# The first MLP's up-projection blocks cast into the buffers that TensorE reads, instead of through staging and memory

## What was changed

Blocks 0 and 1 of up are cast once into the two staging buffers, and TensorE reads them there for group 0; blocks 2 to 7 are cast into the ring, as those of down and gate are, when a slot comes free. All eight are copied to memory from where they lie. The first five casts (two of out, three of up) are issued ahead of the loop. A later cast stands two weight pieces behind the last piece of the block whose slot it takes. The x of the third group is loaded at up piece 9 of group 0. The nominal times of the order are changed too (two examples are shown).

```diff
-    "dn0": 190.0, "ds0": 6.0, "x30": 243.0, "gt0": 252.5, "gs0": 1.65, "s1": 240.0, "period": 136.0, "us": 1.36,
+    "dn0": 190.0, "ds0": 6.0, "x30": 243.0, "gt0": 252.0, "gs0": 2.15, "s1": 240.0, "period": 128.0, "us": 1.36,
...
-    for j in range(8):
-        o += [(T["cv0"] + T["cv"] * j, ("cv", 0, j)), (T["cv0"] + T["cv"] * j + T["cw"], ("cw", 0, j))]
+    o += [(T["cw"] + 5 * j, ("cw", 0, j)) for j in range(2)]
...
     def is_cast(ev):
 
-        return ev[1] == 0 and ev[0] != "up"
+        return ev[1] == 0
...
-    blocks = [(k, g, b // 4) for k, g, b in ORDER if k in ("out", "up", "down", "gate") and b % 4 == 0]
+    blocks = [(k, g, b // 4) for k, g, b in ORDER
+              if k in ("out", "up", "down", "gate") and b % 4 == 0 and (k, g, b // 8) != ("up", 0, 0)]
...
                 elif kind == "up":                                  # TensorE
-                    buf = ring_wait(("up", g, i // 4))
+                    if g == 0 and i < 8:
+                        buf = stage[i // 4]
+                        e.wait_ge(d_stage[i // 4].sem, 16)
+                    else:
+                        buf = ring_wait(("up", g, i // 4))
...
+            def cast(j):                                            # GpSimd
+
+                k, _, b = blocks[j]
+                e.dma_start(out=ring[j % NRING][:].rearrange("p (c n) -> p c n", c=2),
+                            in_=cast_src(k, b)).then_inc(d_cast[j % NRING].sem, 16)
+
+            for j in range(2):
+                cast(j)
+            for b in range(2):
+                e.dma_start(out=stage[b][:].rearrange("p (c n) -> p c n", c=2),
+                            in_=cast_src("up", b)).then_inc(d_stage[b].sem, 16)
+            cast(2)
+
+            seq = [p for p in ORDER if p[0] in ("out", "up", "down", "gate")]
+            casts = {}
+            for j in range(NRING, len(blocks)):
+                if is_cast(blocks[j]):
+                    k, g, b = blocks[j - NRING]
+                    casts.setdefault(seq[seq.index((k, g, 4 * b + 3)) + 2], []).append(j)
             for kind, g, i in ORDER:
...
-                if kind == "cv":
-                    if i >= 2:
-                        e.wait_ge(d_cv["up", i - 2].sem, 16)
-                    e.dma_start(out=stage[i % 2][:].rearrange("p (c n) -> p c n", c=2),
-                                in_=cast_src("up", i)).then_inc(d_stage[i % 2].sem, 16)
+                for j in casts.get((kind, g, i), []):
+                    slot_free(e, j)
+                    cast(j)
...
                 if kind == "cw":                                    # SyncE
-                    e.wait_ge(d_stage[i % 2].sem, d_stage[i % 2].at[i])
-                    e.dma_start(out=scr["up"][i, :, :], in_=stage[i % 2][:]).then_inc(d_cv["up", i].sem, 16)
-                    if i == 7:
-                        e.wait_ge(d_cv["up", 7].sem, 16)
-                        load_x(2)
+                    e.wait_ge(d_stage[i].sem, 16)
+                    e.dma_start(out=scr["up"][i, :, :], in_=stage[i][:]).then_inc(d_cv["up", i].sem, 16)
+                elif (kind, g, i) == ("up", 0, 9):
+                    e.wait_ge(s_up.sem, s_up.at[0, 7])
+                    e.wait_ge(d_cv["up", 1].sem, 16)
+                    load_x(2)
```

More of the change, by code:

```diff
@@ L93 @@
 PACE = {
[3 rows of a table removed]
-    "ps": 53.0, "pa": 57.0, "pv_step": 6.07, "cmP": 50.5, "ctP": 54.3, "cmA": 70.0, "ctA": 72.3, "out": 73.0,
-    "out_step": 1.18, "oe": 77.6, "m2": 94.5, "m3": 95.0, "m3_step": 2.0, "m4": 97.6, "m5": 114.0, "m6": 116.5,
[3 rows of a table added]
+    "ps": 53.0, "pa": 53.0, "pv_step": 6.98, "cmP": 50.5, "ctP": 57.3, "cmA": 70.0, "ctA": 71.3, "out": 74.0,
+    "out_step": 1.18, "oe": 77.6, "m2": 93.5, "m3": 95.0, "m3_step": 2.0, "m4": 98.6, "m5": 113.5, "m6": 115.5,
 }
 PACE0 = {
[3 rows of a table removed]
-    "ps": 55.0, "pa": 55.0, "pv_step": 3.85, "cmP": 50.5, "ctP": 53.3, "cmA": 67.5, "ctA": 66.3, "out": 71.0,
-    "out_step": 1.27, "oe": 72.6, "m2": 84.5, "m3": 86.0, "m3_step": 1.7, "m4": 88.6, "m5": 108.0, "m6": 111.0,
[3 rows of a table added]
+    "ps": 55.0, "pa": 56.0, "pv_step": 3.85, "cmP": 50.5, "ctP": 53.3, "cmA": 67.5, "ctA": 66.3, "out": 71.0,
+    "out_step": 1.27, "oe": 73.6, "m2": 84.5, "m3": 86.0, "m3_step": 1.7, "m4": 89.6, "m5": 108.0, "m6": 111.0,
 }
 TIME = {
-    "a1": 70.0, "f1": 1.02, "a2": 140.0, "f2": 1.0, "a": 32.5, "f": 1.09, "cv": 10.35, "cv0": 23.0, "cw": 9.0,
-    "esk": 14.0, "pwp": 19.0, "wpl": 111.5, "wpp": 226.0, "so": 158.0, "old": 286.5, "up0": 124.0, "us0": 1.73,
[4 rows of a table removed]
[5 rows of a table added]
 }
@@ L333, in build_nc @@
               for i in range(NRING)]
-    d_stage = [signal("d_stage%d" % i, list(range(i, 8, 2)), 16) for i in range(2)]
+    d_stage = [signal("d_stage%d" % i, ["in"], 16) for i in range(2)]
     d_pe = signal("d_pe", list(range(NG)), 16)
@@ L1119, in _ @@
                     if (g, i) == (0, 16):
-                        e.wait_ge(d_cv["up", 6].sem, 16)
+                        e.wait_ge(d_cv["up", 0].sem, 16)
                     h = hr[n % 3][:, 0:M]
@@ L1160, in _ @@
             e.dma_start(out=vsT[:].rearrange("p b d -> p (b d)"), in_=sv_t[:, :]).then_inc(d_c["vsT"].sem, 16)
-            ncast = 0
+            def cast(j):
[14 more added lines that the diff above has]
+                    casts.setdefault(seq[seq.index((k, g, 4 * b + 3)) + 2], []).append(j)
             for kind, g, i in ORDER:
                 M = NR[g]
[L1164 to L1173, removed]
-                if kind == "cv":
-                    if i >= 2:
-                        e.wait_ge(d_cv["up", i - 2].sem, 16)
-                    e.dma_start(out=stage[i % 2][:].rearrange("p (c n) -> p c n", c=2),
-                                in_=cast_src("up", i)).then_inc(d_stage[i % 2].sem, 16)
-                elif kind == "wpl":
+                for j in casts.get((kind, g, i), []):
+                    slot_free(e, j)
+                    cast(j)
+                if kind == "wpl":
                     e.dma_start(out=wp[:].rearrange("p k n -> p (k n)"), in_=w_ple[:, :]).then_inc(d_c["wp"].sem, 16)
```

## The computation

```python
def trunk_layer(x, ...):                      # 16384 prompt rows and 128 x 8 sample rows of 1024, f32
    h = rmsnorm(x, g_pre_mix)
    proj = h @ w_in                           # 1024 x 1280: q, k, v, u
    attn = window attention (128 back, sinks) of q, k, v
    pooled = pool_mix(u_ext, pos, pool_w, pool_scale)
    mix = concat(rmsnorm(attn), rmsnorm(pooled)) @ w_out        # 1024 x 1024
    x = x + rmsnorm(mix, g_post_mix)
    hf = rmsnorm(x, g_pre_mlp)
    ff = square(relu(hf @ w_up)) @ w_down     # 1024 x 4096, 4096 x 1024
    x = x + rmsnorm(ff, g_post_mlp)
    gate = sigmoid(x @ w_ple_gate + b_ple_gate)
    return x + gate * (pe @ w_ple), ...       # new keys, values and pooling inputs too
```

## Where the time went without the edit

| | |
|---|---|
| time, median of 3 runs | 1020.85 us |
| profiled execution's own time | 1019.11 us |
| its span on the slowest core (all cores) | 1017.5 us (997.2 to 1017.5) |
| granted TensorE clock of that core | 0.914 |
| busy: TensorE matmul / VectorE / ScalarE / GpSimd | 825.9 / 485.4 / 405.1 / 420.4 us |
| DMA queues: hardware / software (casts) | 148.09 / 35.98 MB, 42.6% / 18.7% of 16 engines |
| cast of an up block to staging, median to landing | 15.0 us |
| store of an up block to memory, median to landing | 6.7 us |

### Profiler output for the unedited kernel

The page is one execution under the profiler, slowest core; times in us unless marked ns, Lnnn a source line. Parts: engine busy times, 40 slices in busy tenths (PEclk is TensorE's granted clock), DMA queues, the critical chain, the costliest instruction groups (busy, mean ns, idle before and its releaser), DMA issues.

```text
span 1017.5 us, 17300 instructions; the slowest of 8 cores (997.2 to 1017.5 us)
## 1 busy us (share of the span) xinstructions
PE 825.9 (81%) x5134; PEld 478.5 (47%) x5134; DVE 485.4 (48%) x876; ACT 405.1 (40%) x845; POOL 420.4 (41%) x471
## 2 busy tenths in 40 slices
PE   0714656997767789997999998999988999989955
PEld 0412332663535455644555544555544666545623
DVE  3724368799503616634567534765463630522031
ACT  2213325635422424165542365541546531433132
POOL 6003554458237422156742247730538601422144
PEclk9955775997987989999999999999999999989977
DMA  8997996468689879334854345753335655546521
GB/s 156 207 197 177 245 227 186 166 181 190 161 188 257 229 224 292 120 124 145 280 188 145 123 148 168 249 189 125 132 125 174 234 202 207 204 159 205 207 83 62
DMA packets 29576, 185.17 MB, mean 182 GB/s; under 512 B 4624, under 2 KB 5904, under 8 KB 9616
## 3 DMA queue, kind: packets, MB, share of 16 engines
q1 hardware_dynamic: 21808, 148.09, 42.6%
q0 software_dynamic: 7680, 35.98, 18.7%
HBM read 180.20 MB, written 32.90 MB: 209 GB/s over the span
## 4 chain that ended last, share of the span: by engine, by line
PE 50%; DMA 20%; DVE 10%; issue 8%; POOL 6%; ACT 4%; POOLq 0%; DVEq 0%; ACTq 0%; SPq 0%
PE ps L695 21%; PE ps L680 13%; DMA stage<-w_up 7%; PE ps L660 4%; DMA scr_up<-stage 4%; PE ps L706 3%; DMA ring<-w_down 3%; PE ps L513 3%; DVE h1T L1123 2%; POOL ff L1219 2%; DMA scr_gate<-ring 2%; PE ps L521 2%; POOL accX L1148 1%; DMA scr_dn<-ring 1%; DVE rot L1110 1%
## 5 line engine op out<-in xcount | busy, mean ns | idle before, releaser
L695 PE MATMUL ps<-h1T,ring 128*128 128x384 bf16 (+1 forms) x1536 | 254.5, 323 | 16.4 <-DMA ring<-w_down 14.9
L680 PE MATMUL ps<-rot,ring 128*128 128x384 bf16 (+1 forms) x1536 | 251.5, 323 | 11.0 <-DMA ring<-scr_up 6.7
L695 PEld LDWEIGHTS ps<-h1T,ring 128*128 128x128 bf16 x1536 | 151.3, 100 | 112.3 <-issue 26.5
L680 PEld LDWEIGHTS ps<-rot,ring 128*128 128x128 bf16 x1536 | 151.5, 99 | 107.2 <-issue 21.7
L1123 DVE TENSOR_TENSOR h1T<-hr 128x384 bf16<-128x384 bf16 (+1 forms) x192 | 87.2, 462 | 136.9 <-ACT hr L865 135.5
L1148 POOL TENSOR_TENSOR accB<-accB,sq 128x384 f32<-128x384 f32 (+1 forms) x42 | 43.2, 1028 | 242.5 <-ACT sq L734 242.3
L865 ACT ACTIVATE hr<-ps 128x384 bf16<-128x384 f32 (+1 forms) x192 | 87.4, 469 | 105.2 <-PE ps L680 81.2
L1148 POOL TENSOR_TENSOR accP<-accP,sq 128x384 f32<-128x384 f32 (+1 forms) x102 | 104.2, 1022 | 30.7 <-ACT sq L734 26.3
L706 PE MATMUL ps<-rot,ring 128*128 128x384 bf16 (+1 forms) x384 | 74.2, 336 | 19.0 <-ACT rot L886 10.7
L660 PE MATMUL ps<-catT,ring 128*128 128x384 bf16 (+1 forms) x384 | 70.6, 336 | 21.8 <-DVE catT L1098 8.1
L1219 POOL TENSOR_TENSOR ff<-ff,th 128x384 f32<-128x384 f32 (+1 forms) x48 | 45.6, 958 | 63.7 <-DVE th L1134 63.3
(11 more groups left out here) (130 smaller groups left out, 947.7 us busy)
## 6 DMA issues: line engine op xcount, KB each, us to landing
ring<-scr_up SPq DMA_DIRECT2D x48, 1024.0 KB, 5.8
ring<-scr_dn SPq DMA_DIRECT2D x40, 1024.0 KB, 4.8
ring<-scr_out SPq DMA_DIRECT2D x10, 1024.0 KB, 5.0
ring<-scr_gate SPq DMA_DIRECT2D x10, 1024.0 KB, 4.7
xbuf<-xin SPq DMA_DIRECT2D x6, 1536.0 KB, 8.2
stage<-w_up POOLq DMA_DIRECT2D x8, 1024.0 KB, 15.0
scr_up<-stage SPq DMA_DIRECT2D x8, 1024.0 KB, 6.7
ring<-w_down POOLq DMA_DIRECT2D x8, 1024.0 KB, 13.0
```

What stands on the lines that cost most here:

```text
L680: last = e.matmul(ps[:, mlp_bank((kind, g, i)), 0:M], lhsT=buf[:, k * 512 + (i % 4) * 128:k * 512 + (i % 4) * 128 + 128], rhs=rot_of(g, M) ...
L695: last = e.matmul(ps[:, bank, 0:M], lhsT=buf[:, k * 128:(k + 1) * 128], rhs=h1T[:, k, 0:M], start=(k == 0), stop=(k == 31))
```

## A guess before measuring

No engine bounds the first 170 us; the chain of waits passes through staging, where GpSimd stands 59.3 us. About 44 us won, less a few for TensorE: 1020.85 - 41 gives about 980 us, range 952 to 1008.

## Timing with the edit

Change in run time: -1.4%.

The changed kernel takes 1004.78 us (median of 4 runs, 1002.57 to 1007.61), beside 1020.65 us for the kernel before (median of 4). The ratio is 0.9855, with a 95% interval of 0.9829 to 0.9881: about 16 us or 1.5% faster, clear of noise, where 41 us had been forecast. The time lies inside the range of 952 to 1008 us, near its upper end.

What follows compares the result with a forecast made beforehand.

Steps and rivals of the forecast that it cites:

- the waits of GpSimd go, and the start comes earlier: Staging before group 0's MLP: GpSimd's four waits, 59.3 us, go; first up matmul about 45 us earlier, near 128.
- what the start is worth: From first up matmul to the end: about 44 us won, a few go to TensorE, nothing gained behind 362.
- the time won at the gate: Group 0's MLP: 14 casts from about 145 at 12.3 us end near 317, against 361.7 before; about 44 us won.
- The way to the other side: First MLP: late slots and late group 2 x, 14 blocks at some 17 us from 145, about 1040 us; slower 0.11.

## Review

### Why the gain came, and why it was 16 us and not 41

**The cause of the gain.** In the kernel before GpSimd issued the casts of the eight up blocks into two staging buffers, each of which was then stored to memory. GpSimd works in order and stood 59.3 us ahead of such casts, until the buffer's store had landed, and the work of the next group's norm stood behind those casts. The change takes this wait away, and the first up matmul comes 34 us earlier (138.7 for 172.6). That start is worth something only if the third group's x, whose buffer is also the second staging buffer, is there in time: the changed kernel stages two blocks only and loads it at 149.46 us (162.61 before). The kernel before with all eight blocks staged, varied in these two things, shows it (ratio to the kernel before in brackets):

| staging kept, through memory | x behind the last staging store | x early, other buffer |
|---|---|---|
| GpSimd held by the staging stores | 1020.65 us | 1023.78 us (1.0054) |
| staging casts later in the order, GpSimd free | 1018.88 us (0.9975) | 999.13 us (0.9798) |

With GpSimd free and x early the gain is 20 us, which covers the changed kernel's 16. In the run with GpSimd free and x late, the first up matmul came at 138.6, x was issued at 181.43, ScalarE stood 26.06 us for it with a relu behind, TensorE stood 15.56 us behind that relu, and the first down matmul came at 252.2, within 1 us of the 253.0 before.

The late x is not a second wait of the kernel before itself. There no core's ScalarE waits for it, and moving the staging casts put it 19 us later than it had been (181.43 for 162.61). What an x at 162.61 would cost with GpSimd free was not run. The x early alone made the kernel about 5 us slower, so it is not the cause by itself.

The trip through memory was not the cost. The last cell of the table has all eight stores and re-reads and TensorE's waits for those fetches, 11.6 and 11.4 us, and is no slower than the changed kernel's 1004.78. Nor was it the new order: the changed kernel with the old nominal times took 1001.35 us (ratio 0.9823).

The Trainium skill, "DMA: Bandwidth & Descriptors", section "Anatomy of one DMA — SWDGE (gpsimd) path", says that a DMA engine does not wait on semaphores and that the wait is made on the issuing engine's sequencer before the transfer is sent off. The trace agrees: GpSimd stood 28.04 us ahead of the staging cast at 78.43 in the kernel before, and the square sums of the next group's norm (accX) came only behind that cast and two more, at 103.

```profile
78.43 0.55 POOL L1177 DMA_DIRECT2D stage<-w_up  x1 [28.04 <-DMA scr_up<-stage]
...
87.56 0.58 POOL L1177 DMA_DIRECT2D stage<-w_up  x1
102.46 0.53 POOL L1177 DMA_DIRECT2D stage<-w_up  x1 [14.32 <-DMA scr_up<-stage]
103.00 1.00 POOL L1148 TENSOR_TENSOR accX<-accX,sq 128x384 f32<-128x384 f32 x1
```

**Right: the waits of GpSimd go, and the start comes earlier.** The prediction took the first up matmul to come 45 us earlier, near 128. It came 34 us earlier, at 138.7. The 59.3 us of waits were counted almost whole; that the work of groups 0 and 1 ahead of it takes the rest is argued, not tested. In the six variants in which GpSimd was free, its mean over the cores lay between 137.0 and 139.4.

**Incomplete: what the start is worth.** The prediction carried the earlier start to the end but for a few us, and saw a late x of the third group only as a danger of the changed kernel. How much the start depends on it was seen in the kernel before: with GpSimd free and this x issued at 181.43, a start 34 us earlier was worth nothing that can be told from noise (ratio 0.9975, 0.995 to 1.0).

**Wrong in size: the time won at the gate.** This is the term of the sum that failed. Blocks 2 to 7 of up, down and gate are cast into a ring of three buffers, each when its buffer (slot) comes free. The prediction let 14 casts (up blocks 4 to 7, down and gate) begin at about 145 and take 12.3 us each, so that gate's end near 317 and 44 us are won. The rate was nearly right and the start was wrong. They began at 169.25 and ended when the last landed at 346.96: 177.7 us, 12.7 us each. The time won at that point measured 17 us (364.2 before, when the second gate block had landed and its store was sent, to 347.0), and the last gate matmul came 17 us earlier on the slowest core, 9 on the mean of the cores. That the time still lies inside 952 to 1008 us is owed to the width of that range.

```profile
364.23 0.32 SPq L1283 DMA_DIRECT2D scr_gate<-ring  x1
```

The casts ended 30 us later than forecast. Of these, 6 are the rate and 24 the start, and of the 24 the later first up matmul accounts for 11. The other 13 are the slot and GpSimd's place in its program. The ring slot for up block 4 held an output block of group 1 that had been fetched at 86.61, was used only behind 153, among the pieces of up, and was free at 165.6; GpSimd then had square sums of the third group's norm ahead of the cast. Meanwhile the DMA engines were busy 0.17 from 100 to 150 us. With up block 3 cast at 94.01 instead of 139.04, in that idle time, up block 4 was still cast at 168.12 and the kernel took 1006.48 us, so idle DMA time is no use to a cast that has no slot. An earlier start is not won in full either: with x early, up block 4 was cast 4.5 us earlier on the mean of the cores, and the second gate block landed 2 us earlier.

**What the ring gives back.** Of the 18 stores out of the ring, 14 cost 12 us: without them the kernel took 991.22 us, and the second gate cast was issued at 319.0 instead of 335.9. The run took away both the slots' wait for a store and the stores' traffic, and does not tell which of the two it was. TensorE's work went faster as well: from the first up to the first gate matmul it was busy 133.1 us instead of 141.0, at a mean granted clock of 0.90 and 0.93 in the two parts instead of 0.85 and 0.88. Its waits for casts of down and gate stayed near 24 us there (22.0 in the changed kernel). That the casts themselves, three slots deep, hold what is left is argued from these waits; a fourth slot was not tried.

**The way to the other side.** The forecast's slow case was 17 us a cast and a time of 1040 us, partly by a late x of the third group. The casts took 12.7 us each. ScalarE waits 6.1 us for this x in the changed kernel, but with the x loaded early the kernel took 1002.8 us, which cannot be told from 1004.78.

**Left open.** The changed kernel with its x put back behind 181 us was not run, so that it needs the earlier x too is argued from the table and not shown. The 5 us between 1004.78 and 999.13 are not explained.

### What to carry to other kernels

When one engine's waits are taken away and the time does not move, look at what else hangs on the same buffers, and at what the edit itself moved: here the staging buffer was also an input's buffer, and putting the staging later put that input 19 us later. A cast that is to use idle transfer time needs a free buffer at that time, so read when the slot's last user runs before counting on the transfer's rate. Traffic through memory can be on the path or off it: the re-reads of the eight blocks cost nothing that could be seen, the stores out of the ring 12 us.

### What the runs showed that was not expected

A start 34 us earlier for the first up matmul, with the third group's x issued 19 us later, was worth nothing that could be told from noise. This x 44 us earlier, with GpSimd still waiting, was about 5 us slower (ratio 1.0054, 1.0031 to 1.0078). The same two edits together took 20 us off.

A late transfer holds an engine that does not use it, through the engines that work in order: one load, issued 32 us later than in the changed kernel (181.43 for 149.46), stopped ScalarE for 26.06 us and through a relu of another group TensorE for 15.56 us, although neither relu nor matmul uses that load.
